# Second block's latents: query blocks between the two halves of the transposes, keys normed in halves behind the queries

**Profiler page.** One profiled execution on the slowest core, in us unless ns is written; L12 is line 12 of the kernel. 1 busy time (PEld: TensorE's weight loads), 2 busy tenths in 40 slices (PEclk: granted clock), 3 DMA queues, 4 the chain that ended last, 5 costly groups with the idle time before them and its releaser, 6 DMA issues. The chain is left out here.

```text
span 3884.6 us, 52194 instructions
## 1 busy us (share of the span) xinstructions
PE 3523.8 (91%) x22038; PEld 2767.7 (71%) x22038; DVE 1752.6 (45%) x2866; ACT 916.1 (24%) x1658; POOL 341.4 (9%) x277
## 2 busy tenths in 40 slices
PE   6989668887889899999997699899999999999998
PEld 3757447675667688888886476686667788887877
DVE  2258785543335622223452454431226544444556
ACT  2146523322332500000112133200003311111112
POOL 0000156651000000000000000000000000000000
PEclk8999778998999999999998898999999999999999
DMA  6146311110012311112331000111124111113434
GB/s 199 51 58 205 125 34 35 35 41 12 17 55 71 114 44 49 49 49 87 99 113 57 33 1 23 44 33 33 49 78 134 60 49 49 45 43 115 140 109 146
DMA packets 217114, 270.26 MB, mean 70 GB/s; under 512 B 11084, under 2 KB 177266, under 8 KB 216627
## 3 DMA queue, kind: packets, MB, share of 16 engines
q1 hardware_dynamic: 211595, 247.87, 20.0%
q10 hardware_dynamic: 3192, 11.17, 1.6%
q0 software_dynamic: 2096, 7.87, 0.5%
HBM read 232.80 MB, written 34.08 MB: 69 GB/s over the span
## 5 line engine op out<-in xcount | busy, mean ns | idle before, releaser
L1932 PE MATMUL psum<-hT_hi,wcut_lo 128*128 128x512 f32 x1856 | 590.9, 395 | 30.0 <-DVE hT_lo L1971 16.8
L1934 PE MATMUL psum<-hT_hi,wcut_hi 128*128 128x512 f32 x1856 | 583.1, 391 | 0.0
L1936 PE MATMUL psum<-hT_lo,wcut_hi 128*128 128x512 f32 x1856 | 583.0, 391 | 0.0
L1932 PEld LDWEIGHTS psum<-hT_hi,wcut_lo 128*128 128x128 f32 x1856 | 351.1, 189 | 110.6 <-issue 20.6
L1936 PEld LDWEIGHTS psum<-hT_lo,wcut_hi 128*128 128x128 f32 x1856 | 350.8, 189 | 73.6
L1934 PEld LDWEIGHTS psum<-hT_hi,wcut_hi 128*128 128x128 f32 x1856 | 351.1, 189 | 73.1
L1914 DVE CAST wcut_hi<-raw 128x1024 fp32r<-128x1024 f32 x256 | 177.0, 692 | 486.9 <-PE psum L1936 463.2
L1932 PE MATMUL psum<-wcut_hi,xcut_lo 128*128 128x512 f32 x1120 | 348.5, 392 | 19.0 <-DVE xcut_lo L2050 13.8
L1936 PE MATMUL psum<-wcut_lo,xcut_hi 128*128 128x512 f32 x1120 | 347.6, 392 | 0.0
L1934 PE MATMUL psum<-wcut_hi,xcut_hi 128*128 128x512 f32 x1120 | 347.5, 392 | 0.0
L1031 POOL TENSOR_TENSOR st<-st,nhalf 128x1 f32<-128x1 f32 (+1 forms) x77 | 61.6, 807 | 3087.4 <-DVE st L672 3087.4
(11 more groups left out here) (433 smaller groups left out, 4678.3 us busy)
## 6 DMA issues: line engine op xcount, KB each, us to landing
raw<-in_w_ffn_down SPq DMA_DIRECT2D x88, 512.0 KB, 3.5
raw<-in_w_ffn_up SPq DMA_DIRECT2D x66, 512.0 KB, 3.8
slot<-in_ada_w SPq DMA_DIRECT2D x24, 1024.0 KB, 11.6
raw<-in_w_in SPq DMA_DIRECT2D x28, 512.0 KB, 5.0
raw<-in_w_ffn_gate SPq DMA_DIRECT2D x22, 512.0 KB, 3.9
slot<-in_w_in SPq DMA_DIRECT2D x10, 1024.0 KB, 6.3
raw<-in_w_out SPq DMA_DIRECT2D x16, 512.0 KB, 3.6
x_one<-xrow SPq DMA_DIRECT2D x16, 512.0 KB, 2.7
```

Source lines behind the costliest of these rows:

```text
L1932: pe.matmul(outs[i], al, bs[i][0], start=start, stop=False, skip_group_check=True)
L1934: pe.matmul(outs[i], ah, bs[i][0], start=False, stop=False, skip_group_check=True)
L1936: mm = pe.matmul(outs[i], ah, bs[i][1], start=False, stop=stop, skip_group_check=True)
```

**Timings so far.**

| what | value |
|---|---|
| time, median of 3 runs (lowest to highest) | 3883.5 us (3882.94 to 3890.79) |
| profiled execution: its own time, its span | 3885.93 us, 3884.6 us |
| TensorE matmul busy, share of the span | 3523.8 us, 91% |
| VectorE busy | 1752.6 us, 45% |
| ScalarE busy | 916.1 us, 24% |
| mean granted TensorE clock, share of full speed | 0.943 |

**Task.**

```python
u = _rmsnorm(h, g_mix_pre[i])
z = u @ w_in[i]
a_b, a_c, a_x, q_lat, kv_lat, k_rope, gate_a, gate_b = jnp.split(z, split_pts, axis=-1)
...
q = (_rmsnorm(q_lat, g_q_lat[i]) @ w_q_up[i]).reshape(bsz, s, N_HEADS, QK_DIM)
kv = (_rmsnorm(kv_lat, g_kv_lat[i]) @ w_kv_up[i]).reshape(bsz, s, N_HEADS, NOPE_DIM + V_DIM)
...
k_pe = _rope(k_rope[:, :, None, :], positions)
```

**Patch.**

- The latents' weights come in two groups, queries (384 columns) and keys (288), into a place of their own, `wlat`; their loads are issued ahead of the tail's last stores, behind the last cut of `down`'s weights.
- `lat` and what goes with it moves to a place that the tail doesn't use; the fences `p2` and `lat2` are gone on TensorE, VectorE and ScalarE.
- TensorE's order becomes: transposes of tiles 0 to 3, query blocks of tiles 0 to 3, transposes of tiles 4 to 7, query blocks of tiles 4 to 7, the transpose of the positions (bank 0), eight key blocks, transposes of the queries' latents, `q2`, and then the transposes of the keys' latents.
- VectorE norms the queries over eight tiles ahead of taking the positions out of bank 0, and the keys in two halves of four tiles; it takes the queries' turned latents out behind the second half. The query latents' outputs are shared by VectorE and ScalarE (even and odd tiles), the keys' come behind the rotation of `q2`.

```diff
+    r = region(H0 + 8192, W1)
     K.lat, K.sq2 = r.take("lat", 8, 672), r.take("sqb", 8, 384)
...
+    K.wlat = [region(0, 3072).take("wlat", 8, 384), region(3072, 5376).take("wlat", 8, 288)]
...
-LAT2 = [(0, 256), (256, 256), (512, 160)]
+LAT2 = {"q": (0, 384), "k": (384, 288)}
...
 def lat2_sync(sp, K):
...
+    sp.wait_ge(*V.at(("cut", "down", 2 * NM - 1)))
+    for i, (key, (o, n)) in enumerate(LAT2.items()):
+        sp.dma_start(K.wlat[i], I["w_in_2"][0][:, 1536 + o:1536 + o + n].rearrange("(k p) c -> p k c", p=128)).then_inc(
+            *D[f"w{i}"].up(("lat2", key), 16))
     whole_load(sp, K, 3, ("q2", 0), I["w_q_up_2"][0][:, 0:384], 3, 384)
-    fence(sp, K, "p2")
-    stored(sp, K, "p2")
+    sp.wait_ge(*T.at(("used", "down", 2 * NM - 1)))
...
+def lat2_block(pe, K, key, t):
+
+    T, V, S, D, B = K.T, K.V, K.S, K.D, K.bank
+    o, n = LAT2[key]
+    w = K.wlat[0 if key == "q" else 1]
+    if t % 4 == 0:
+        pe.wait_ge(*D["w0" if key == "q" else "w1"].at(("lat2", key)))
+        for E in (V, S):
+            pe.wait_ge(*E.at(("hT", "p2", t + 3)))
+    pe.wait_ge(*B.free(t))
+    for k in range(8):
+        mm = pe.matmul(bank(K, t)[:, 0:n], K.hT2[:, k, t * 128:(t + 1) * 128], w[:, k, :], start=k == 0, stop=k == 7,
+                       skip_group_check=True)
+    mm.then_inc(*T.up(("lat2", key, t)))
+    B.until(t, S if t % 2 else V, ("lat2", key, t))
...
 def lat2_tensor(pe, K):
...
+    P = K.posts["p2"]
+    for t in range(4):
+        post_turn(pe, K, P, t, (2 * t, 2 * t + 1))
+    for t in range(4):
+        lat2_block(pe, K, "q", t)
+    for t in range(4, NT):
+        post_turn(pe, K, P, t, (4 + 2 * (t % 2), 5 + 2 * (t % 2)))
+    T.mark(("end", "p2"))
+    for t in range(4, NT):
+        lat2_block(pe, K, "q", t)
+    pe.wait_ge(*V.at("pos rows"))
+    pe.wait_ge(*B.free(0))
+    pe.transpose(bank(K, 0)[:, 0:8], K.pos_f[0:8, :], K.ident[0:8, 0:8]).then_inc(*T.up("pos"))
+    B.until(0, V, "pos")
     for t in range(NT):
...
+        lat2_block(pe, K, "k", t)
+    pe.wait_ge(*V.at("q normed"))
+    for t in range(NT):
+        pe.wait_ge(*B.free(t))
+        for j in range(3):
+            tr = pe.transpose(bank(K, t)[:, j * 128:(j + 1) * 128], K.lat[:, t, j * 128:(j + 1) * 128], K.ident)
+        tr.then_inc(*T.up(("qlT", t)))
+        B.until(t, S if t % 2 else V, ("qlT", t))
+
+
+def lat2_turn_k(pe, K):
+    T, V, S, B = K.T, K.V, K.S, K.bank
+    for t in range(NT):
+        if t % 4 == 0:
+            pe.wait_ge(*V.at(("k normed", t // 4)))
+        pe.wait_ge(*B.free(t))
+        for j in range(2):
+            tr = pe.transpose(bank(K, t)[:, j * 128:(j + 1) * 128], K.lat[:, t, 384 + j * 128:512 + j * 128], K.ident)
+        tr.then_inc(*T.up(("klT", t)))
+        B.until(t, S if t % 2 else V, ("klT", t))
+    T.mark(("end", "lat2"))
+
+
+def lat2_norm(v, K, key, ts, a, n, event):
...
+    v.tensor_tensor(sq, x_, x_, MUL).then_inc(*V.up())
+    v.wait_ge(*V.own())
+    v.tensor_reduce(s_, sq, AX, ADD).then_inc(*V.up())
+    v.wait_ge(*V.own())
+    variance(v, K, ("l2v", *key), s_, n, 1e-6)
+    v.wait_ge(*G.at(("l2r", *key)))
+    v.tensor_tensor(x_, x_, r_.unsqueeze(2).to_broadcast([128, nt, n]), MUL).then_inc(*V.up(event))
...
 def lat2_vector(v, K):
...
+    lat2_rows_vector(v, K, "q", HALVES[0])
     v.wait_ge(*D["pos"].at("pos"))
     v.tensor_copy(K.pos_f[0:8, :], K.pos_i[0:8, :].bitcast(I32)).then_inc(*V.up("pos rows"))
-    rows_out(0)
+    lat2_rows_vector(v, K, "q", HALVES[1])
+    for h in range(2):
+        v.wait_ge(*S.at(("lat2", "q", 4 * h + 3)))
+    lat2_norm(v, K, ("q",), slice(0, 8), 0, 384, "q normed")
     v.wait_ge(*T.at("pos"))
     v.tensor_copy(K.pos, bank(K, 0)[:, 0:8]).then_inc(*V.up("pos"))
-    rows_out(1)
+    lat2_rows_vector(v, K, "k", HALVES[0])
...
+    v.wait_ge(*S.at(("lat2", "k", 3)))
+    lat2_norm(v, K, ("k", 0), HALVES[0], 384, 256, ("k normed", 0))
+    lat2_rows_vector(v, K, "k", HALVES[1])
+    v.wait_ge(*S.at(("lat2", "k", 7)))
+    lat2_norm(v, K, ("k", 1), HALVES[1], 384, 256, ("k normed", 1))
+    for t in range(0, NT, 2):
+        v.wait_ge(*T.at(("qlT", t)))
+        for j in range(3):
+            v.tensor_scalar(K.qlT[:, j, t * 128:(t + 1) * 128], bank(K, t)[:, j * 128:(j + 1) * 128], col(K, "q_lat", j), None,
+                            MUL).then_inc(*V.up(("qlT", t)))
...
 def up_tensor(pe, K, key):
...
+    if key[1] == 0:
+        for E, t in ((V, NT - 2), (S, NT - 1)):
+            pe.wait_ge(*E.at(("qlT" if key[0] == "q2" else "klT", t)))
     for t in range(NT):
...
+    if key == ("q2", 0):
+        lat2_turn_k(pe, K)
     pe.wait_ge(*V.at(("rows2", *key)))
...
     rows_sync(sp, K, "down", NM, P2_ROWS[2], "down")
+    lat2_sync(sp, K)
     for t in range(4, NT):
         post_store(sp, K, P["p2"], t)
-    lat2_sync(sp, K)
     att2_sync(sp, K)
```

More of the change, by code:

```diff
@@ L360, in layout @@
     K.ang, K.nn, K.rr = r.take("ang", 128), r.take("nn", 128), r.take("rr", 128)
+    assert r.at <= H0 + 17408
+    K.wlat = [region(0, 3072).take("wlat", 8, 384), region(3072, 5376).take("wlat", 8, 288)]
     r = region(P8, W1)
@@ L2422, in lat2_sync @@
 def lat2_sync(sp, K):
[L2423 to L2426, removed]
+    I, D, T, V = K.I, K.D, K.T, K.V
+    sp.wait_ge(*V.at(("cut", "down", 2 * NM - 1)))
+    for i, (key, (o, n)) in enumerate(LAT2.items()):
+        sp.dma_start(K.wlat[i], I["w_in_2"][0][:, 1536 + o:1536 + o + n].rearrange("(k p) c -> p k c", p=128)).then_inc(
+            *D[f"w{i}"].up(("lat2", key), 16))
@@ L2434, in lat2_tensor @@
 def lat2_tensor(pe, K):
     T, V, S, D, B = K.T, K.V, K.S, K.D, K.bank
[L2436 to L2451, removed]
@@ L2452, in lat2_tensor @@
-    pe.wait_ge(*V.at("kv normed"))
-    for t in range(NT):
[L2454 to L2462, removed]
+    P = K.posts["p2"]
+    for t in range(4):
+        post_turn(pe, K, P, t, (2 * t, 2 * t + 1))
@@ new lines, in lat2_norm @@
+def lat2_norm(v, K, key, ts, a, n, event):
+    V, G = K.V, K.G
+    t0, nt = ts.start, ts.stop - ts.start
+    x_, sq, s_, r_ = K.lat[:, ts, a:a + n], K.sq2[:, ts, 0:n], K.st[:, t0:ts.stop], K.st[:, 16 + t0:16 + ts.stop]
+    v.wait_ge(*V.own())
+    v.tensor_tensor(sq, x_, x_, MUL).then_inc(*V.up())
+    v.wait_ge(*V.own())
+    v.tensor_reduce(s_, sq, AX, ADD).then_inc(*V.up())
+    v.wait_ge(*V.own())
+    variance(v, K, ("l2v", *key), s_, n, 1e-6)
+    v.wait_ge(*G.at(("l2r", *key)))
+    v.tensor_tensor(x_, x_, r_.unsqueeze(2).to_broadcast([128, nt, n]), MUL).then_inc(*V.up(event))
@@ new lines, in lat2_rows_vector, with lat2_rows_scalar @@
+def lat2_rows_vector(v, K, key, ts):
+    T, V = K.T, K.V
+    o, n = LAT2[key]
+    for t in range(ts.start, ts.stop, 2):
+        v.wait_ge(*T.at(("lat2", key, t)))
+        v.tensor_copy(K.lat[:, t, o:o + n], bank(K, t)[:, 0:n]).then_inc(*V.up(("lat2", key, t)))
+def lat2_rows_scalar(s, K, key, ts):
+    T, S = K.T, K.S
+    o, n = LAT2[key]
+    for t in range(ts.start + 1, ts.stop, 2):
+        s.wait_ge(*T.at(("lat2", key, t)))
+        s.activation(K.lat[:, t, o:o + n], bank(K, t)[:, 0:n], ACT.Copy).then_inc(*S.up(("lat2", key, t)))
@@ L2465, in lat2_vector @@
+HALVES = (slice(0, 4), slice(4, 8))
 def lat2_vector(v, K):
     T, V, S, G, D = K.T, K.V, K.S, K.G, K.D
[L2467 to L2473, removed]
+    lat2_rows_vector(v, K, "q", HALVES[0])
     v.wait_ge(*D["pos"].at("pos"))
     v.tensor_copy(K.pos_f[0:8, :], K.pos_i[0:8, :].bitcast(I32)).then_inc(*V.up("pos rows"))
-    rows_out(0)
+    lat2_rows_vector(v, K, "q", HALVES[1])
+    for h in range(2):
+        v.wait_ge(*S.at(("lat2", "q", 4 * h + 3)))
+    lat2_norm(v, K, ("q",), slice(0, 8), 0, 384, "q normed")
@@ L2529, in lat2_vector @@
         v.tensor_tensor(K.kpe[:, :, o:o + 16], ra, rb, op).then_inc(*V.up())
+    V.mark(("end", "lat2"))
 def lat2_scalar(s, K):
     T, V, S = K.T, K.V, K.S
[L2534 to L2545, removed]
+    for h in range(2):
+        lat2_rows_scalar(s, K, "q", HALVES[h])
+    lat2_rows_scalar(s, K, "k", HALVES[0])
+    for j in range(2):
+        s.wait_ge(*V.at(("angle", j)))
+        s.activation(K.trig[:, j, :], K.rr, ACT.Sin).then_inc(*S.up(("trig", j)))
@@ new lines, in lat2_scalar, with lat2_keys_vector @@
+    lat2_rows_scalar(s, K, "k", HALVES[1])
+    for t in range(1, NT, 2):
+        s.wait_ge(*T.at(("qlT", t)))
+        for j in range(3):
+            s.activation(K.qlT[:, j, t * 128:(t + 1) * 128], bank(K, t)[:, j * 128:(j + 1) * 128], ACT.Copy,
+                         scale=col(K, "q_lat", j)).then_inc(*S.up(("qlT", t)))
+    S.mark(("end", "lat2"))
+def lat2_keys_vector(v, K):
+    T, V = K.T, K.V
+    for t in range(0, NT, 2):
+        v.wait_ge(*T.at(("klT", t)))
+        for j in range(2):
+            v.tensor_scalar(K.kvlT[:, j, t * 128:(t + 1) * 128], bank(K, t)[:, j * 128:(j + 1) * 128], col(K, "kv_lat", j), None,
+                            MUL).then_inc(*V.up(("klT", t)))
@@ L2548, in lat2_pool, with lat2_keys_scalar @@
+def lat2_keys_scalar(s, K):
+    T, S = K.T, K.S
```

(27 more changed lines are left out.)

**Predicted.** The prediction took a chain alternating between TensorE and VectorE to bound the core. `q2` starting at about 2161 instead of 2185.5 gives 24.5 us, less 0.7, about 24 us: 3860 us, range 3853 to 3869 us.

**Outcome.** Faster: a run takes 0.71% less time than it did.

The changed kernel takes 3858.5 us (median of 4 runs, 3853.45 to 3861.64) beside 3884.55 us for the kernel before. The ratio is 0.9929, with a 95% interval of [0.9912, 0.9946]: faster by 26 us.

A forecast was written before the change was run, and what follows sets the result against it.

The forecast's parts named there:

- The fill and its delay of the tail: Between the transposes' halves: first query half fills TensorE's gap, 2049 to 2070; last turned output near 2083, second half ends 2106.
- What bank 0 gave back: Ahead of the key blocks: positions hold bank 0 until the queries' norm, first block waits until about 2119, losing 12 to 13 us.
- What is left ahead of `q2`: After the keys: half their norm (about 5 us) and four query outputs (3.5 us) remain; `q2` starts at about 2161.
- The step that missed: Behind `q2`: the keys' transposes fit in TensorE's wait for the rotation, and the keys' outputs cost about 0.7 us.
- The sum: Whole kernel: 24.5 us from `q2`'s earlier start less 0.7, about 24 us, for 3860 us.

**Why the prediction was right.**

**The main cause.** The kernel became 26 us faster because the first half of the queries' product (22.57 us) now runs in the 14 us in which TensorE had waited for the tail, that is, for VectorE and ScalarE to norm the last four tiles, and because less VectorE work stands between the last latent block and `q2`. The first part is called the fill here. With all transposes put back ahead of the query blocks, and everything else kept, the kernel took 3872.3 us beside 3882.7 us for the kernel before, a ratio of 0.9973 [0.9963, 0.9984]; the changed kernel had 0.9929 [0.9912, 0.9946]. So the rest of the change is worth about 10 us. In the traces the stretch between the last latent block and `q2` became 24.6 us shorter, and a wait of 12.75 us for bank 0, which was not there before, took about half of that back. The fill is worth 14 to 16 us: 14 by the medians (3872.3 less 3858.5), 16 when each kernel is compared with the kernel before that was measured beside it. In the trace it is 10.9 us at the start of `q2`, and 1.7 us more behind it, as the 32 transposes behind the rotation of `q2` took 5.34 us without the fill and 3.67 with it; that difference is one of the granted clock (0.68 and 1.00), and it isn't shown to come from the fill.

**The fill and its delay of the tail.** It was said that the first query half fills the gap from about 2049 us and ends near 2070, that VectorE's in-order output of tile 4 then holds back the sum of tile 7 until 2074.5, that the last turned output comes near 2083 and the second half ends at 2106. The changed kernel reached this stage 2.16 us later than the kernel before; with that offset taken off, the half began at 2049.3, the sum ended at 2076.4, the last output at 2084.9 and the second half at 2106.1. Two small misses cancelled, by luck: the first half took 22.57 us and not 20.9, the sum and the last output came 1.9 us late, and the second half lost nothing to the clock, where 2 us had been set aside. The Trainium skill (PSUM — Partial Sum Buffer, section "Engine vs sequencer instructions") says that the queues of ScalarE and VectorE are strictly first in, first out. The trace agrees: the sum of tile 7 stood behind the output of tile 4 and ended at 2076.4 instead of 2069.2, 7.2 us later than before, with the offset off.

**What bank 0 gave back.** It was said that the first key block waits for the positions' copy, which VectorE makes only behind the queries' norm, until about 2119 us, and that 12 to 13 us of the gain go back there. The trace shows 12.75 us of idle time released by that copy, and a start at 2119.0 with the offset off. The keys' product was to end near 2152 and ended at 2153.1; it took 34.10 us, with the granted clock at about 0.5 until 6 us into it. With the copy ahead of the norm, one move of two lines, the idle time was 0.35 us, the keys' product took 31.28 us, `q2` started 15.15 us earlier and the kernel took 3847.5 us (0.9914 [0.9897, 0.993] of the kernel before). So the stall was on the path, and the queries' norm, though moved ahead of the keys' product, ran beside no matmul in the kernel as changed.

**What is left ahead of `q2`.** It was said that half of the keys' norm (about 5 us) and four query outputs (3.5 us) remain, so that `q2` starts at about 2161 us. They took 4.95 and 3.19 us, and `q2` started at 2161.8 with the offset off. The stretch from the last latent block to `q2` became 24.6 us shorter (33.3 to 8.7). Of these, 12.1 are the queries' norm, whose gain was lost again to the wait for bank 0. 3.9 are the halves, as a run with the keys normed whole showed (`q2` 3.9 us later). The remaining 8.6 lie behind the norms. In the kernel before, 11.8 us passed between the end of the last norm and `q2`, as its chain of waits shows:

```profile
2171.44 2.30 DVE lat L2512
...
2185.53 17.43 PE psum L2581 x48
```

They became 3.2 us, as the queries' outputs are shared with ScalarE and the keys' outputs and rotation are put off. That is read from the traces; no run took these two apart.

**The step that missed.** It was said that the keys' transposes and outputs between `q2` and its rotated transposes cost about 0.7 us. That term held: those transposes started 22.68 us after `q2` instead of 21.85, 0.8 us more. What was left out is how long they take. The forecast had no term for it, but they took 3.67 us at a granted clock of 1.00, where the kernel before took 6.64 us at 0.53:

```profile
2207.38 6.64 PE L2592 MATMUL psum<-ident,qkb 128*96 128x128 f32 x32 [4.44 <-DVE qkb L2625]
```

So 2.1 us were gained, and not 0.7 lost, between the starts of `q2` and of the keys' and values' product (a lead of 23.74 us over the kernel before became 25.88). The miss is small, and it isn't shown to be a lasting gain of the change: with the positions' copy ahead of the norm, and with all transposes ahead of the query blocks, the same 32 transposes in the same order took 6.51 and 5.34 us.

**The sum** was 24 us, for 3860 us; measured were 3858.5 us. Some 3 us of the gain are the higher clock of the 32 transposes (6.64 less 3.67), which the forecast didn't have; in so far the number agrees by luck. The end of the span gained 1.3 us more than the start of the keys' product; no run was made on that, and the changed kernel's own runs span 8 us.

**What to carry to other kernels.**

Walk a changed order engine by engine, and at each wait ask what the releasing engine has ahead of it in its own program. A tiny copy (0.16 us here) behind a norm of 12 us held a PSUM bank and with it TensorE. When work is moved into a gap, add what it delays: 22.6 us put into a gap of 14 us brought 11 us at the start of `q2` and 14 to 16 in the whole kernel, because VectorE's next steps wait for the transposes behind it (the sum of tile 7 came 7.2 us later). A stage's end that stays where it was can hide a gain and a loss of the same size: the last latent block ended 0.9 us later than before, though the first had started 27.6 us earlier.

**What the runs showed of the hardware.**

The granted clock behind a short wait did not follow from the length of the wait alone. In the changed kernel (windows: length, busy us of PE, PEld, DVE, ACT and POOL, PEclk, DMA share, GB/s):

```profile
2047.60:2049.50 1.90, 1.90 (x19) 1.73 (x16) 1.90 (x8) 1.90 (x10) 0.00 (x0) 1.00 0.02 2
2049.50:2051.40 1.90, 0.07 (x1) 0.00 (x0) 1.71 (x7) 1.79 (x8) 0.00 (x0) 1.00 0.00 0
2051.40:2053.00 1.60, 1.53 (x3) 0.97 (x4) 0.15 (x1) 1.49 (x3) 0.25 (x1) 0.61 0.04 10
2053.00:2055.00 2.00, 2.00 (x4) 1.01 (x3) 1.22 (x2) 0.74 (x2) 1.28 (x2) 0.50 0.00 0
2055.00:2057.00 2.00, 2.00 (x7) 1.14 (x6) 1.35 (x2) 0.59 (x1) 0.53 (x1) 0.96 0.00 0
...
2084.00:2086.00 2.00, 1.93 (x8) 1.53 (x8) 1.06 (x5) 1.08 (x5) 0.00 (x0) 0.53 0.00 0
2086.00:2087.30 1.30, 0.00 (x0) 0.00 (x0) 1.30 (x5) 1.30 (x5) 0.00 (x0) 1.00 0.00 0
2087.30:2089.00 1.70, 1.64 (x5) 1.06 (x6) 0.84 (x3) 0.57 (x2) 0.00 (x0) 1.00 0.00 0
```

TensorE had made transposes at 2.4 GHz and then waited for 1.9 us. The clock stayed at 2.4 GHz in this wait and fell to 1.2 GHz only about 0.3 us after the first query half had begun at 2051.47; it came back shortly after 2055. That half took 22.57 us, the second 20.88. At 2086 the reverse: transposes at 1.2 GHz, then a pause of 1.4 us in which the clock stood at 2.4 GHz, and the second half began at 2.4 GHz and lost nothing. Both durations came out alike in the three other kernels that have these two halves: with the positions' copy ahead of the norm, with the keys normed whole, and with the keys' transposes ahead of `q2`.

Behind the rotation of `q2` it was less steady. These are the windows of the 32 transposes, first before and after the change, then with the positions' copy ahead of the norm, with all transposes ahead of the query blocks, and with the keys normed whole:

```profile
2207.40:2213.80 6.40, 6.40 (x32) 6.11 (x33) 2.24 (x4) 1.78 (x3) 0.00 (x0) 0.53 0.00 0
```

```profile
2186.60:2190.10 3.50, 3.47 (x32) 3.50 (x33) 3.42 (x10) 1.78 (x3) 0.00 (x0) 1.00 0.02 5
```

```profile
2169.40:2175.90 6.50, 6.50 (x33) 6.12 (x34) 3.75 (x10) 1.78 (x3) 0.00 (x0) 0.55 0.01 3
```

```profile
2195.00:2200.30 5.30, 5.30 (x33) 5.07 (x34) 3.65 (x10) 1.78 (x3) 0.00 (x0) 0.68 0.02 3
```

```profile
2186.70:2190.40 3.70, 3.63 (x33) 3.66 (x34) 3.62 (x10) 1.78 (x3) 0.00 (x0) 1.00 0.02 4
```

The last four kernels have the same instructions there and the same wait of 3.3 us ahead of them, yet the clock was 1.00, 0.55, 0.68 and 1.00. The Trainium skill (TensorE: Matmul & The Clock Gate, section "Part 1: The HAM clock gate") says that the window over which activity is watched runs freely and doesn't reset when a kernel starts, so that the point of the change depends on where in it the first matmul lands. That would fit these four rows, but no run here varied that place alone, so the cause stays open. At the first query half the fall came about 0.3 us after its start in all four kernels that have it, so there the point did not vary. What is shown is the price: up to 2.8 us on a stretch of 3.7 us.
